# Projection pieces, a reciprocal in halves and the order of the first expert loads in a decoder block with 32 experts

**Profile.** How to read it: one execution, slowest core, us unless ns; L and a number is a source line. 1 busy time by engine, 2 the same in 40 slices (tenths; PEclk the granted TensorE clock), 3 DMA queues, 4 the chain that set the end, 5 groups by cost and what they waited for, 6 DMA issues and landing times.

```text
span 1281.2 us, 18814 instructions
## 1 busy us (share of the span) xinstructions
PE 1195.1 (93%) x8161; PEld 668.6 (52%) x8161; DVE 337.1 (26%) x615; ACT 144.5 (11%) x263; POOL 55.3 (4%) x120
## 2 busy tenths in 40 slices
PE   4999999999999999999989998979999999999896
PEld 2887678776545445454434434345344455444442
DVE  2273433538521212112111211111112112121113
ACT  0241310012110000010100000000000000100002
POOL 6000120111000000000000000000000000000000
PEclk9999999999999999999999999989999999999999
DMA  9933443559899999999999999999999999999994
GB/s 362 340 133 131 159 171 133 199 191 378 359 388 424 424 424 424 424 426 424 426 425 423 427 426 422 425 421 424 417 425 425 426 424 426 425 423 427 425 423 196
DMA packets 67332, 467.40 MB, mean 365 GB/s; under 512 B 4838, under 2 KB 6816, under 8 KB 34212
## 3 DMA queue, kind: packets, MB, share of 16 engines
q1 hardware_dynamic: 65664, 462.06, 87.7%
q0 software_dynamic: 1136, 3.69, 0.9%
q10 hardware_dynamic: 436, 0.29, 0.1%
HBM read 464.96 MB, written 1.06 MB: 364 GB/s over the span
## 4 chain that ended last, share of the span: by engine, by line
PE 71%; DMA 13%; SPq 10%; DVE 2%; ACT 2%; issue 1%; POOL 0%; DVEq 0%; POOLq 0%
PE PS L1594 25%; PE PS L1646 13%; PE PS L1299 11%; SPq L414 10%; DMA ring<-in_exp_w_up 6%; DMA VM_t<-in_exp_w_up 5%; PE PS L1567 4%; PE PS L1575 3%; PE PS L1519 2%; DMA ring<-in_w_ada 2%; PE PS L1446 1%; PE PS L1639 1%; PE PS L1296 1%; PE PS L1506 1%; PE PS L1596 1%
## 5 line engine op out<-in xcount | busy, mean ns | idle before, releaser
L1594 PE MATMUL PS<-ring,GAB_t 128*64 128x256 f32 (+1 forms) x2416 | 380.3, 461 | 18.3 <-DMA ring<-in_exp_w_up 13.6
L1594 PEld LDWEIGHTS PS<-ring,GAB_t 128*64 128x64 f32 x2416 | 178.8, 138 | 189.8 <-issue 124.2
L1646 PE MATMUL PS<-ring,PR_t 128*64 128x512 f32 x832 | 188.7, 594 | 15.2 <-ACT PR_t L724 14.7
L1299 PE MATMUL PS<-hT_t,ring 128*128 128x256 f32 x608 | 137.9, 383 | 0.0
L1299 PEld LDWEIGHTS PS<-hT_t,ring 128*128 128x128 f32 x608 | 113.2, 190 | 18.4 <-issue 2.5
L1646 PEld LDWEIGHTS PS<-ring,PR_t 128*64 128x64 f32 x832 | 61.9, 136 | 107.9 <-issue 102.3
L1151 DVE TENSOR_SCALAR PR_t<-PS 128x256 f32<-128x256 f32 x64 | 27.2, 424 | 233.7 <-PE PS L1596 233.7
L1141 DVE TENSOR_SCALAR PR_t<-PS 128x512 f32<-128x512 f32 x32 | 22.1, 692 | 250.8 <-PE PS L1596 250.8
L1078 DVE TENSOR_TENSOR PR_t<-PS,GAB_t 64x512 f32<-64x512 f32 x32 | 21.9, 684 | 210.4 <-PE PS L1646 210.4
L1567 PEld LDWEIGHTS PS<-QK_t,hT_t 128*128 128x128 f32 x512 | 59.9, 196 | 18.6 <-issue 18.1
L1567 PE MATMUL PS<-QK_t,hT_t 128*128 128x128 f32 x512 | 62.9, 282 | 6.2 <-issue 5.9
(11 more groups left out here) (328 smaller groups left out, 932.0 us busy)
## 6 DMA issues: line engine op xcount, KB each, us to landing
ring<-in_exp_w_gate SPq DMA_DIRECT2D x52, 2048.0 KB, 31.8
ring<-in_exp_w_down SPq DMA_DIRECT2D x52, 2048.0 KB, 33.2
ring<-in_exp_w_up SPq DMA_DIRECT2D x50, 2048.0 KB, 32.9
ring<-in_w_ada SPq DMA_DIRECT2D x12, 2048.0 KB, 9.0
ring<-in_w_in SPq DMA_DIRECT2D x10, 2048.0 KB, 14.5
extra_half<-in_exp_w_up SPq DMA_DIRECT2D x7, 2048.0 KB, 31.7
extra_half<-in_exp_w_gate SPq DMA_DIRECT2D x6, 2048.0 KB, 31.1
extra_half<-in_exp_w_down SPq DMA_DIRECT2D x6, 2048.0 KB, 34.2
```

The source lines that it names most:

```text
L1299: last = M.matmul(PS[:, 4 + i % 4, 0:T], w[:, k, c0:c0 + P], x[:, k, :], start=(k == 0), stop=(k == k_all - 1))
L1594: last = M.matmul(o, x[:, s, :], quarters(chunk(mat, s))[:, js, h, :], start=(s == 0), stop=False, tile_position=(0, 64 * h))
L1646: last = M.matmul(PS[64 * h:64 * h + 64, 3, :], hidT[:, q, 64 * f:64 * f + 64], chunk(mat, 4 * (q // 2) + 2 * f + q % 2)[:, 512 * h:512 * ...
```

**Timings so far.**

- median of 3 runs: 1285.75 us (1283.91 to 1286.79)
- profiled execution: its own time: 1282.94 us
- profiled execution: span: 1281.2 us
- TensorE busy: 1195.1 us, 93% of the span
- weight loads of TensorE: 668.6 us, 52%
- VectorE, ScalarE, GpSimd busy: 337.1, 144.5, 55.3 us
- HBM read: 464.96 MB; 364 GB/s with the writes, over the span
- SyncE issues the two loads of w_out: 276.62 us
- SyncE issues the first expert half: 295.94 us
- the product with w_out (line 1519): 309.76 us, 27.47 us long
- SyncE issues the load behind the product with w_out: 337.25 us
- gather for expert 0, its gate projection: 348.33 us, 352.54 us
- SyncE issues the eleventh expert half (w_down of expert 1): 356.17 us
- VectorE's scale2 at 296.90 us waited for norm2's DMA: 0.53 us
- VectorE's reciprocal of line 976: 285.13 us, 6.55 us long

**Task.**

```python
for _ in range(DEPTH):                      # DEPTH 1; x is 1 x 256 x 1024, all float32
    h = rms_norm(x, norm1_g) * (1 + scale1) + shift1
    proj = h @ w_in
    p_rwkv, q, k, v, g_a, g_b = jnp.split(proj, cuts, axis=-1)
    y_a = rwkv7_mixer(p_rwkv, ...) @ w_branch_a
    y_b = moba_attention(heads(q), heads(k), heads(v)).reshape(B, T, MOBA_WIDTH) @ w_branch_b
    mixed = (jax.nn.sigmoid(g_a) * y_a + jax.nn.sigmoid(g_b) * y_b) @ w_out
    x = x + gate1 * mixed
    h2 = rms_norm(x, norm2_g) * (1 + scale2) + shift2
    x = x + gate2 * moe_ffn(h2, ...)        # top 4 of 32 experts
return rms_norm(x, normf_g)

# moe_ffn, for each of 32 experts e (three 1024 x 1024 matrices, 4 MB each)
gt = jnp.minimum(h @ w_gate[e] + b_gate[e], SWIGLU_LIMIT)
up = jnp.clip(h @ w_up[e] + b_up[e], -SWIGLU_LIMIT, SWIGLU_LIMIT)
hid = (up + 1) * gt * jax.nn.sigmoid(SWIGLU_ALPHA * gt)
y = y + comb[..., e:e + 1] * (hid @ w_down[e] + b_down[e])
```

**Change tried.** SyncE issues the halves (1, 0), (2, 0) and (2, 1) as soon as the recurrence's outputs are read, before it waits for the tile sums by w_branch_b, and (1, 1) after the first three quarters of the product with w_out. That product is reordered: for the second block of tokens both column halves go over the first unit, which is then given back, and after that over the second. In the two chunks of the recurrence one tile is made in four parts of two steps instead of three parts, half a tile is split around the first squaring's two groups, and the next part is put ahead of a wait. A tile is split around the attention's transposes. VectorE makes a reciprocal of 1024 columns in two halves with a tile's read between them, and subtracts the rounded gate biases after the sixth gated sum and not after the third. The increment of a semaphore that nobody waits for is dropped.

```diff
+            sp.wait_ge(sem["y_read"], TT)
+            load_half(1, 0)
+            load_half(2, 0)
+            load_half(2, 1)
             wait_multiplied(U_WB)
             load_half(0, 0)
-            sp.wait_ge(sem["y_read"], TT)
-            load_half(1, 0)
             sp.wait_ge(sem["yf_ready"], 1)
-            for m in (2, 3):
-                load_half(m, 0)
-                load_half(m, 1)
+            load_half(3, 0)
+            load_half(3, 1)
             wait_multiplied(U_WA)
             load_half(0, 1)
+            sp.wait_ge(sem["out_half"], 1)
+            load_half(1, 1)
             wait_multiplied(U_OUT + 1)
-            load_half(1, 1)
             load_half(4, 0)
...
             dve.wait_ge(sem["gn_std"], 1)
-            link(V.reciprocal(SIGf, SIGf))
-            read_tiles(AFTER_CHUNKS + 2, AFTER_CHUNKS + 4)
+            link(V.reciprocal(SIGf[:, 0:512], SIGf[:, 0:512]))
+            read_tiles(AFTER_CHUNKS + 2, AFTER_CHUNKS + 3)
+            link(V.reciprocal(SIGf[:, 512:1024], SIGf[:, 512:1024]))
+            read_tiles(AFTER_CHUNKS + 3, AFTER_CHUNKS + 4)
...
-                if m == 2:
+                if m == 5:
                     take_rest(0, slice(0, 96))
...
             run(AFTER_V, AFTER_PT)
+            tile(AFTER_PT, (0, 3))
             pe.wait_ge(sem["att_ready"], 1)
...
-            run(AFTER_PT, AFTER_PV)
+            tile(AFTER_PT, (3, 8))
...
-                    if q < 3:
-                        tile(at, ((0, 3), (3, 6), (6, 8))[q])
+                    tile(at, (2 * q, 2 * q + 2))
...
-                    tile(at + 2 + (k - 1) // 2, half[(k - 1) % 2])
+                        if k == 1:
+                            tile(at + 2, (2 * g, 2 * g + 2))
+                    if k > 1:
+                        tile(at + 2 + (k - 1) // 2, half[(k - 1) % 2])
...
+                tile(at + 4, (4, 6))
                 pe.wait_ge(sem["level_read"], level_index(c, 5, "N", 1) + 1)
...
-                tile(at + 4, half[1])
+                tile(at + 4, (6, 8))
...
+            for h in range(2):
+                mix(0, h, range(KC)).then_inc(sem["mix_done"], 1)
+            for h in range(2):
+                last = mix(1, h, range(4))
+            last.then_inc(sem["out_half"], 1)
+            for h in range(2):
+                mix(1, h, range(4, KC)).then_inc(sem["mix_done"], 1)
```

More of the change, by code:

```diff
@@ L284, in block_kernel @@
                     pool_chain dve_chain act_chain
-                    gathering_ready weighted_ready pt_full pt_read cnt_full gather_full gather_read out_read combined sel_ready
+                    gathering_ready weighted_ready pt_full pt_read cnt_full gather_full gather_read out_read out_half sel_ready
                     gate_first up_first down_first gate_done up_half_done up_done down_done t1_ready sg_ready up_read hid_ready hidT_full hidT_read
@@ L1509, in _, with mix @@
             pe.wait_ge(sem["yb_read"], KC)
[L1510 to L1521, removed]
+            def mix(a, h, ks):
+                for k in ks:
+                    u = U_OUT + k // 4
+                    if a == h == 0:
+                        if k % 4 == 0:
+                            full(u)
+                        pe.wait_ge(sem["z_read"], k + 1)
+                    w = unit(u).rearrange("p (k n) -> p k n", k=4)
+                    last = M.matmul(PS[:, 4 + 2 * a + h, :], zT[:, k, P * a:P * a + P], w[:, k % 4, 512 * h:512 * h + 512],
+                                    start=(k == 0), stop=(k == KC - 1))
+                return last
+            for h in range(2):
[5 more added lines that the diff above has]
+                mix(1, h, range(4, KC)).then_inc(sem["mix_done"], 1)
             def begin_sum(a):
@@ L1569, in gather, with combine @@
                         last.then_inc(sem[done], 1)
-            def combine(weighted, expert_out, done):
+            def combine(weighted, expert_out, done=None):
                 for a in range(TT):
@@ L1576, in combine @@
                                         start=False, stop=True, skip_group_check=True)
-                last.then_inc(sem[done], 1)
+                if done:
+                    last.then_inc(sem[done], 1)
             quarters = lambda a: a.rearrange("p (j h n) -> p j h n", j=2, h=2)
@@ L1674, in expert @@
                     if p:
-                        combine(PWT[:, 1 - pp], OUTe, "combined")
+                        combine(PWT[:, 1 - pp], OUTe)
                     if e == BIAS_AT:
```

**Forecast.** The prediction took the end to be bound by the expert-weight DMA stream that TensorE's arrival at expert 0 starts. Waits filled, 4.3 us, less 0.8 us of contention gave 3.5 us less: 1282.2 us, range 1278.5 to 1286.0.

**After the run.** Run time went up by 1.0%.

The changed kernel takes 1297.49 us (median of 4 executions, 1296.02 to 1300.10), the kernel before 1284.83 us beside it. The ratio is 1.0105, 95% interval 1.0092 to 1.0118: 12.7 us slower. The profiled execution took 1300.1 us, the longest of the four; its span is 1298.3 us.

A forecast was written before the change was run, and what follows sets the result against it.

The forecast's parts named there:

- The end is TensorE's arrival at expert 0 plus a fixed number of bytes: Expert-weight stream: TensorE's arrival at expert 0 starts it; gapless DMA at 417 to 427 GB/s then sets the end.
- The three early loads and the half given back bring nothing by themselves: Expert loads: they close the first gap, some 4 us, but lengthen the second, as the eleventh load still needs TensorE.
- Of 6.3 us of TensorE's waits 4.3 us are filled: Recurrence and attention: projection pieces put where TensorE idles 6.3 us together; 4.3 us taken as filled.
- The five waits: TensorE idle before the product with V (2.1 us), behind the reciprocal (1.2), at attention transposes (1.1), in the recurrence (1.0, 0.9).
- The early loads cost 0.8 us through contention: Modulation rows and norm2: early loads share the DMA engines with them, delaying VectorE's gated sums; 0.8 us counted lost.
- its strongest way to the other side: Branch-A projection: norm2 8 us late stalls its fifth tile, whole gain goes, end near 1288.5 us; slower overall given 0.09.
- the sum: Whole kernel: 4.3 us of filled TensorE waits against 0.8 us lost to contention, 3.5 us less.

**Why the prediction was wrong.**

**The main cause.** The change is 12.7 us slower (ratio 1.0105, 1.0092 to 1.0118) because three expert halves were issued some 20 us earlier, from 275.6 us on, right behind the loads of w_out. They kept SyncE's DMA queue full while GpSimd's queue was fetching modulation rows, norm2 and the expert biases. Norm2 reached VectorE at 306.9 us instead of 296.9 us, and the last of the rows behind it ScalarE at 323.6 us instead of 301.5 us. VectorE's gated sums stand behind both, and TensorE waited 8.7 us in the branch-A projection and 5.2 us in the product with w_out. With only these three loads put back the changed kernel took 1278.75 us; with only these three loads moved, the kernel before went from 1283.76 to 1307.39 us.

**What the prediction said, step by step.**

The end is TensorE's arrival at expert 0 plus a fixed number of bytes: this held. The eleventh expert half, the first that must wait for expert 0, was issued 16.5 us later and the span was 17.1 us longer; with the early loads put back it was issued 4.45 us earlier and the span was 4.2 us shorter. The rate from there on is 421 to 428 GB/s in full slices.

The three early loads and the half given back bring nothing by themselves: this held for the half given back. Without early loads, and with the biases subtracted behind the third gated sum, the kernel took 1283.60 us without it and 1284.00 us with it; with the subtraction behind the sixth, 1278.55 and 1278.75 us. That the early loads cannot gain is consistent with the trace, in which the DMA engines are only a quarter busy from 332 to 350 us because every free buffer is full; but they are not free either.

Of 6.3 us of TensorE's waits 4.3 us are filled: held. The five waits are gone from the trace, and TensorE's gain at the eleventh half is 4.45 us with the loads put back and 4.29 us with the pieces and the halved reciprocal alone.

The early loads cost 0.8 us through contention: this is the step that failed. The runs show 18.7 us (1297.49 us with them, 1278.75 us with them put back). The prediction named the mechanism, and as its strongest way to the other side it had norm2 8 us late, a stall at the fifth tile of the branch-A projection and the kernel at 1288.5 us. Norm2 was 10 us late and the stall came at that tile; but the prediction took this for improbable and still priced it too low. Three things were missing. First, in the kernel before SyncE issued nothing between 277.5 and 295.9 us. Its queue ran dry, and from 292 to 294 us GpSimd's queue alone moved packets; from 283.6 to 295.6 us it had 56.4% of the engines' time. With a backlog beside it it had 24.3%. Second, the biases and the modulation row gate2 stand behind norm2 in the same queue and were left out of the sum; their lateness was the second stall, 5.2 us. Third, TensorE lost its clock in both stalls: the granted clock is 0.50, that is 1.2 GHz, from 304 to 312 and from 328 to 332 us, in and behind the waits of 8.7 and 5.2 us, and the two stages, the branch-A projection (11.2 us longer than before) and the product with w_out (8.2 us longer), are longer by 5.5 us beyond the waits themselves (11.2 + 8.2 - 8.7 - 5.2); with the early loads put back, where neither wait is there, they were longer by 0.3 us together. The Trainium skill, "TensorE: Matmul & The Clock Gate", section "Part 1: The HAM clock gate", says that a monitor sets the array's clock by how busy it has recently been, with 1.2 GHz at idleness; this trace agrees.

**The share of the smaller queue.** From 293 to 307 us in the changed kernel, until norm2 had landed, SyncE's queue moved 459 packets and GpSimd's 456, but 3.75 MB against 1.56 MB. The Trainium skill, "DMA: Bandwidth & Descriptors", section "Queues, rings and completion order", says that each DMA engine goes round the queues that have work, a packet at a time. The trace agrees. Over 283.6 to 295.6 us it is 519 packets against 303, as GpSimd's rows were only starting there: from 284 to 286 us it was 181 against 19. What a turn is worth depends on the packets: in the kernel before w_out's carried 4 KB (80 packets and 0.32 MB against GpSimd's 83 and 0.34 MB from 288 to 290 us), an expert half's 16 KB (92 packets, 1.51 MB from 300 to 304 us). So beside expert halves GpSimd's rows, at one packet each turn, get the smaller part of the bytes.

With one early half instead of three, norm2 was exactly as late (306.88 us) and the kernel took 1293.26 us. So norm2's lateness did not grow with the megabytes queued. That it is enough for SyncE's queue to have some work until its next loads come at 291 us is argued from this, not shown: it was not tried with a smaller half, and from 292 to 296 us, around the end of the early half and the start of those loads, GpSimd's queue moved 201 packets against 74 without norm2 landing earlier.

**What the prediction did not see on the other side.** It took the later subtraction of the bias remainders for no term at all. It is what lets the faster arrival through. With the pieces, the halved reciprocal and the subtraction behind the third gated sum, executions took 1277.78 to 1286.79 us, median 1283.60 us against 1283.76 us before. TensorE reaches the branch-A projection 4.7 to 4.8 us earlier, at 291.1 to 291.2 us. The last of the rows that ScalarE waits for came at 298.4 us in the profiled short execution, and at 302.8 us in a long one of the kernel that also gives the half back, where TensorE waited 4.33 us for the fourth gated sum; before it was 301.5 us. Only one long execution was profiled, so that the others are long for the same reason is argued. With the subtraction behind the sixth sum and nothing else altered the kernel took 1277.58 to 1278.94 us, median 1278.55 us. In the changed kernel as a whole this part was hidden under the early loads' cost.

The row that comes last is gate2's, which the subtraction does not read. ScalarE waits for it because one semaphore counts all eight rows. In the long execution the gate and up biases landed about 10 us after their issue, by 296 us, and gate2's at 302.8 us; in the changed kernel the biases had all landed by 319 us and gate2's row came at 323.6 us. A kernel that counts the six rows apart was not tried.

What stays open: why gate2's row lands in some executions some 4 us later than in others. The traces show that it does (12.0 and 16.3 us from issue), not what sets it.

**What to carry to other kernels.**

Before bulk transfers are moved earlier, look at what other queues fetch in that stretch: a wait of 0.5 us on a small transfer, as here on norm2, means that it has no slack left, and here the rows issued after it in the same queue were late with it. Ask of a prefetch whether there is both idle DMA time and a buffer that would otherwise be filled too late; here the stream was started by TensorE, so loads issued earlier only filled the same ten buffers sooner. When an engine is made to arrive earlier, move what waits for transfers that may come late behind the work that has its data (here 5 us of the median), and look whether its semaphore also counts transfers that it does not read.

**What the runs showed of the hardware.**

GpSimd's queue had 56.4% of the DMA engines' time beside a SyncE queue that ran dry, and 24.3% beside one that did not, over the same 12 us; in the second case a 512 KB row load took 23.5 us from issue to landing and not 11.7, and the 128 KB row that was last behind it took 35.0 us and not 11.1.

While both queues had work they moved packets one for one, 459 against 456 from 293 to 307 us, though SyncE's carried more: 3.75 MB against 1.56 MB. With one early half instead of three it was 299 against 301 from 296 to 308 us.

TensorE's granted clock was 0.50, 1.2 GHz, at the end of waits of 8.7 and 5.2 us and in the first microseconds behind them; the projection and the product that they fell in took 5.5 us more than the 13.9 us of waits account for.
